# RWKV-7 prompt mixing: from 128-token chunks one at a time to pairs of 64-token chunks as 64x64 tiles

### What is the reference?

```python
def rwkv7(p, shift_prev, S0, lp):
    p_prev = jnp.concatenate([shift_prev[:, None, :].astype(dt), p[:, :-1]], axis=1)
    xs = p + (p_prev - p) * lp['rwkv_mu']
    r, k, v, w_lo, a_lo, g_lo = _split(xs, [...])
    w = -jax.nn.softplus(-(lp['rwkv_w0'] + jnp.tanh(w_lo) @ lp['rwkv_w2'])) - 0.5
    decay = jnp.exp(-jnp.exp(w.astype(F32)))
    a = jax.nn.sigmoid(lp['rwkv_a0'] + a_lo @ lp['rwkv_a2'])
    g = jax.nn.sigmoid(g_lo) @ lp['rwkv_g2']
    kk = heads(k * lp['rwkv_k_k'])
    kk = kk / jnp.maximum(jnp.sqrt(jnp.sum(kk * kk, -1, keepdims=True)), 1e-12)
    k = k * (1 + (a - 1) * lp['rwkv_k_a'])
    a_vec, b_vec = -kk, kk * a_h

    def step(S, inp):
        r_t, w_t, k_t, v_t, a_t, b_t = inp
        sa = jnp.einsum('bhvk,bhk->bhv', S, a_t)
        S = S * w_t[:, :, None, :] + sa[..., None] * b_t[:, :, None, :] + v_t[..., None] * k_t[:, :, None, :]
        return S, jnp.einsum('bhvk,bhk->bhv', S, r_t)

    S_T, y = lax.scan(step, ...)
    y = head_norm(y, lnx_w, lnx_b, RWKV_GN_EPS)
    bonus = jnp.sum(r_h * k_h * lp['rwkv_r_k'], -1, keepdims=True) * v_h
    out = (y + bonus).reshape(B, T, RWKV_W) * g
```

### What was edited?

- A step of the loop takes two chunks of 64 tokens. A matrix of one chunk and two heads fills the 128 partitions as two 64-row halves; a product is eight matmuls of 64x64 on the two diagonal quarters of the array (`tiles`), and its result is 128 x 256 instead of 128 x 512. With four 16-token blocks to a chunk, Q4, Q2T and Y2 are left out.
- The state is kept transposed and scaled to the next chunk's middle (`stm`); the decay is applied in one operation per 64 tokens.
- The inverse of step n is issued between the parts of step n - 1's recurrence.
- Operands (running log-decays, exponentials, A, R, B, K) are computed for all 1024 tokens ahead of the loop, the output gate and the bonus are products over 512 tokens, and head norm, gate and bonus are applied to 1024 tokens after the loop. GpSimd's copies in the loop are gone.
- The loops over the two layers and over the chunks are written out on each engine.

```diff
-                  ("rk", 4), ("qn", 1), ("kn", 1), ("fb", 1)):
+                  ("rk", 4), ("lw", 2), ("lb", 2), ("qn", 1), ("kn", 1), ("fb", 1)):
...
-            with pe.Fori(0, DEPTH) as l:
+            for l in range(DEPTH):
...
-                beside = {2: gates_of_first, 3: gates_of_second, 4: key_norms}
+                beside = {2: gates_of_first, 3: gates_of_second, 4: key_norms, 5: gates_of_output, 7: first_bonus}
...
+                def g_rows(m):
...
+                    for a in range(2):
+                        last = mm(ps[:, 6 + a, :], lora[64:P, P * m:P * m + P], xs[64:P, 6, 512 * a:512 * a + 512])
...
+                def bonus(m):
...
+                    for a in range(2):
+                        last = mm(ps[:, 6 + a, :], blk[:, :], xs[:, m, 512 * a:512 * a + 512])
...
+                rows2 = (slice(0, HD), slice(HD, P))
+
+                def tiles(bank, lhsT, rhs):
+
+                    for q in range(4):
+                        for r in rows2:
+                            last = mm(ps[r, bank, HD * q:HD * q + HD], lhsT[r, q, :], rhs[r, q, :])
+                    return last
...
+                def scores(c, name):
...
+                    for q in range(4):
+                        j, m = q // 2, q % 2
+                        t = HD * (2 * c + j)
+                        for r in rows2:
+                            if name == "L":
+                                last = mm(ps[r, 1, HD * q:HD * q + HD], ar[r, m, 2 * c + j, 0:HD], bk[r, 0, m, t:t + HD])
+                            else:
+                                last = mm(ps[r, 0 if name == "Lab" else 2, P * q:P * q + P], bk[r, 0 if name == "Lab" else 1, m, t:t + HD], ar[r, m, 2 * c + j, :])
...
+                def power(c, name):
...
+                    if name == "D4":
+                        pe.wait_ge(*dv("Lrk"))
+                        pe.wait_ge(*ac("D2T"))
+                        IV_PE.mark(tiles(0, sl[7], sl[6]), iv_pe, "D4")
+                        IV_PE.mark(tiles(1, sl[6], sl[7]), iv_pe, "D4T")
+                        IV_PE.mark(tiles(2, sl[6], sl[8]), iv_pe, "Z2")
+                    if name == "D8":
+                        pe.wait_ge(*ac("D4T"))
+                        IV_PE.mark(tiles(3, sl[5], sl[4]), iv_pe, "D8")
+                        pe.wait_ge(*dv("Z2"))
+                        IV_PE.mark(tiles(4, sl[4], sl[8]), iv_pe, "Z3")
...
+                def u_rows(c, j):
+
+                    pe.wait_ge(*rw_of(c)[0](f"x{j}"))
+                    for m in range(2):
+                        for r in rows2:
+                            last = mm(ps[r, 5, 256 + HD * m:256 + HD * m + HD], tt[r, 2 * j + m, :], x0[r, m, :])
+                    RW_PE.mark(last, rw_pe, f"U{j}")
...
+                for c in range(NTT):
+                    n = c + 1
+                    more_ = n < NTT
+                    if more_:
+                        scores(n, "Lab")
+                        scores(n, "L")
+                    x_rows(c, 0)
+                    if more_:
+                        scores(n, "Lk")
+                    y_rows_early(c, 0)
+                    if more_:
+                        power(n, "D2")
+                    u_rows(c, 0)
+                    state_early(c, 0)
+                    if more_:
+                        power(n, "D4")
+                    state(c, 0)
+                    if more_:
+                        power(n, "D8")
+                    x_rows(c, 1)
+                    if more_:
+                        power(n, "Z4")
+                    y_rows_early(c, 1)
+                    u_rows(c, 1)
+                    if more_:
+                        inverse(n, "Q")
+                    state_early(c, 1)
+                    state(c, 1)
+                    if more_:
+                        inverse(n, "Q2")
+                        turned(n, "V")
+                        inverse(n, "Y1")
+                        turned(n, "B")
+                        inverse(n, "TT")
+                        turned(n, "K")
...
+                over_heads(0, mixB[:, 0, 0:T], "mu0")
+                over_heads(1, mixB[:, 1, 0:T], "mu1")
+                fox_q_third(l, J_FQ, 0)
                 for m in range(2):
...
+                    pe.wait_ge(pq_act, PQ_ACT.at(l, f"sq{m}"))
+                    over_heads(m, xs[:, m, 0:T], f"va{m}")
                 fox_q_third(l, J_FQ, 1)
...
+                om_(v.memset(zr, 1.0), "zr")
...
+                for m in range(2):
+                    om_(v.tensor_tensor_scan(cumt[m], zr, sw[:, m, 0:T], 0.0, ALU.mult, ALU.add), f"cs{m}")
...
+                    om_(v.scalar_tensor_tensor(ar[:, m, :, 0:HD], chunked(kk_, m), -1.0, pe65[m][:, :, 0:HD], ALU.mult, ALU.mult), f"A{m}")
+                    om_(v.tensor_tensor(ar[:, m, :, HD:P], chunked(xs, m), pe65[m][:, :, 1:], ALU.mult), f"R{m}")
+                    om_(v.tensor_tensor(k2(bk[:, 0, m, :]), chunked(bv, m), c65[m][:, :, 1:], ALU.mult), f"B{m}")
+                    om_(v.tensor_tensor(k2(bk[:, 1, m, :]), chunked(xs, 2 + m), c65[m][:, :, 1:], ALU.mult), f"K{m}")
...
+                def state_scaled(c, j):
...
+                    RW_DVE.mark(v.tensor_tensor(stm, ps[:, 7, 0:P].rearrange("p (m d) -> p m d", m=2),
+                                                ff[:, :, 2 * c + j].unsqueeze(2).to_broadcast((P, 2, HD)), ALU.mult), rw_dve, f"s{j}")
...
+                    qm(v.scalar_tensor_tensor(y, two(2 * m), -1.0 / HD, y, ALU.mult, ALU.add), f"yc{m}")
...
+                    qm(v.scalar_tensor_tensor(y, y, col("lw", m), xs[:, m, 0:T], ALU.mult, ALU.mult), f"n{m}")
...
-                with a.Fori(0, NTT) as c:
...
+                for m in range(2):
+                    on((op_dve, OP_DVE.at(l, f"rel{m}")))
+                    OP_ACT.mark(act(pe65[m], c65[m], ACT.Exp, scale=-KAPPA), op_act, f"pe{m}")
+                    OP_ACT.mark(act(c65[m], c65[m], ACT.Exp, scale=KAPPA), op_act, f"pi{m}")
...
```

More of the change, by code:

```diff
@@ L178, in build @@
         prB = 7 * PW + 7 * XW
-        m_d, m_n, m_dt, m_u, m_ui = (region((wdf, WM + P * i), P) for i in range(5))
+        m_d, m_n, m_dt, m_u, m_ui = (region((wdf, WM + HD * i), HD) for i in range(5))
+        ident2 = region((wdf, WM + 5 * HD), HD)
         rows = region((wdf, 640), 3, RW)
@@ L185, in build @@
+        x0, us2 = (region((big, XW * 4 + 4 * HD * 2 + P * i), 2, HD) for i in range(2))
+        xw = xT[:, :, :].rearrange("p a b -> p (a b)")
+        ar = region((xw, 0), 2, 2 * NTT, P)
+        bk = region((xw, 4 * T), 2, 2, T)
+        c65 = [region(b, 2 * NTT, HD + 1) for b in ((sil, 0), (big, prB))]
+        pe65 = [region(b, 2 * NTT, HD + 1) for b in ((sil, 2 * NTT * (HD + 1)), (big, prB + 2 * NTT * (HD + 1)))]
+        stout = region((big, prB + 1536), 2, P)
         f0 = prB + 2560
-        st = region((big, f0), 2, HD)
@@ L187, in build @@
-        stm = region((big, f0 + 128), 2, HD)
+        stm = region((big, f0), 2, HD)
+        zr = region((big, 6 * XW), T)
+        cumt = [b[:, 0:T] for b in (region((sil, 2 * NTT * (HD + 1)), 2 * NTT * (HD + 1)), region((big, prB + 2 * NTT * (HD + 1)), 2 * NTT * (HD + 1)))]
         small = region((big, f0 + 256), 96)
-        kpos, kneg, fmid, cbon, stats, mv, rstd = (small[:, a:b] for a, b in
-            ((0, 2), (2, 4), (4, 6), (8, 12), (12, 36), (36, 44), (44, 48)))
+        mid, fm_, ff = (region((big, f0 + 352 + 4 * NTT * i), 2, 2 * NTT) for i in range(3))
@@ L191, in build @@
+        assert f0 + 352 + 12 * NTT <= mixB0 - NT
+        cbon, stats, mv, rstd = (small[:, a:b] for a, b in ((8, 12), (12, 36), (36, 44), (44, 48)))
+        rkc = small[:, 50:52]
         kac = small[:, 48:50]
[L192 to L197, removed]
         c0 = 6 * XW
         km = region((big, c0), XW)
-        pinv = region((big, c0), 2, P)
@@ L656, in _ @@
             pool.dma_start(ptab[:, :], I["page_table"].rearrange("b j -> (b j)").unsqueeze(0)).then_inc(table_in, 16)
-            with pool.Fori(0, DEPTH) as l:
+            for l in range(DEPTH):
                 pool.wait_ge(evac[0], l * HALF + 1)
@@ L683, in _ @@
                                        shout[:, m, 1:]).then_inc(shift_out, 16)
[L685 to L697, removed]
+                pool.wait_ge(pr_dve, PR_DVE.at(l, "xs5"))
                 pool.dma_start(nat[0:HD].rearrange("v b (h k) -> v (b h) k", h=RH),
@@ new lines, in inverse @@
+                def inverse(c, name):
+                    dv, ac = iv_of(c)
+                    if name == "Q":
+                        pe.wait_ge(*dv("Z4"))
+                        IV_PE.mark(tiles(1, sl[8], sl[0]), iv_pe, "Q")
+                        IV_PE.mark(tiles(2, sl[0], sl[8]), iv_pe, "QT")
+                        for q in range(4):
+                            for r in rows2:
+                                last = mm(ps[r, 3, HD * q:HD * q + HD], sl[8][r, q, :], ident2[r, :])
+                        IV_PE.mark(last, iv_pe, "M")
+                    if name == "Q2":
+                        pe.wait_ge(*ac("Q"))
```

(210 more changed lines are left out.)

490 lines of the change are left out of this document (206 added, 284 removed).

### What did one profiled run look like?

The page is one execution under the profiler, slowest core; times in us unless marked ns, Lnnn a source line. Parts: engine busy times, 40 slices in busy tenths (PEclk is TensorE's granted clock), DMA queues, the critical chain, the costliest instruction groups (busy, mean ns, idle before and its releaser), DMA issues.

```text
span 4400.2 us, 58099 instructions
## 1 busy us (share of the span) xinstructions
PE 4099.8 (93%) x21754; PEld 3061.5 (70%) x21754; DVE 1383.6 (31%) x2997; ACT 664.5 (15%) x1307; POOL 293.6 (7%) x518
## 2 busy tenths in 40 slices
PE   8888999988899999999998889999889899999998
PEld 5677668765457888866656776778555588887665
DVE  3344322334224333300043442233442333332000
ACT  2222101244100000000022221013431000000000
POOL 1000000220200000000010000003211000000000
PEclk9998999998899999999998899999989899999998
DMA  4300020122721111121123001101335111112111
GB/s 126 25 0 0 15 59 25 51 76 87 260 68 29 48 38 48 42 79 40 33 75 14 0 0 31 49 24 47 118 120 203 49 48 38 48 38 85 40 46 52
DMA packets 277958, 250.05 MB, mean 57 GB/s; under 512 B 24636, under 2 KB 237696, under 8 KB 276496
## 3 DMA queue, kind: packets, MB, share of 16 engines
q1 hardware_dynamic: 244400, 144.89, 13.2%
q0 software_dynamic: 33376, 102.70, 7.0%
HBM read 214.70 MB, written 32.83 MB: 56 GB/s over the span
## 4 chain that ended last, share of the span: by engine, by line
PE 82%; DVE 7%; issue 6%; POOLq 2%; POOL 1%; ACT 1%; DMA 0%; DVEq 0%; ACTq 0%
PE ps L858 78%; PE ps L862 4%; POOL big L758 1%; POOLq L757 1%; POOLq L758 1%; DVE hT L2294 0%; DVE hT L1677 0%; DVE big L1899 0%; ACT wd L2638 0%; DVE big L1907 0%; DVE big L1869 0%; DVE big L1871 0%; DVE big L1862 0%; DVE big L1867 0%; DVE big L1865 0%
## 5 line engine op out<-in xcount | busy, mean ns | idle before, releaser
L858 PE MATMUL ps<-hT,ring 128*128 128x352 f32 (+1 forms) x3712 | 1067.5, 438 | 12.2 <-DVE hT L2294 6.1
L858 PEld LDWEIGHTS ps<-hT,ring 128*128 128x128 f32 x3712 | 708.8, 193 | 317.8 <-issue 25.6
L858 PE MATMUL ps<-big,wd 128*128 128x352 f32 (+3 forms) x2576 | 700.2, 431 | 9.7 <-DVE big L1869 7.2
L858 PEld LDWEIGHTS ps<-big,wd 128*128 128x128 f32 (+2 forms) x2576 | 455.0, 189 | 250.4 <-issue 16.1
L858 PE MATMUL ps<-xT,ring 128*128 128x264 f32 x1408 | 345.6, 389 | 11.5 <-DVE xT L2322 11.5
L858 PEld LDWEIGHTS ps<-xT,ring 128*128 128x128 f32 x1408 | 269.5, 192 | 58.8 <-DVE xT L2322 12.3
L858 PE MATMUL ps<-hT,wd 128*128 128x264 f32 (+1 forms) x1184 | 275.0, 410 | 0.0
L858 PEld LDWEIGHTS ps<-ring,hT 128*128 128x128 f32 (+1 forms) x2304 | 259.9, 183 | 16.1 <-issue 13.5
L858 PE MATMUL ps<-ring,hT 128*128 128x128 f32 (+1 forms) x2304 | 265.1, 275 | 2.6 <-ACT xT L2517 2.6
L858 PE MATMUL ps<-big 128*128 128x128 f32 (+5 forms) x1492 | 216.7, 306 | 23.9 <-DVE big L1871 7.7
L858 PEld LDWEIGHTS ps<-hT,wd 128*128 128x128 f32 (+1 forms) x1184 | 204.7, 183 | 38.5 <-DVE hT L2230 2.8
(11 more groups left out here) (380 smaller groups left out, 3849.9 us busy)
## 6 DMA issues: line engine op xcount, KB each, us to landing
ring<-in_w_in SPq DMA_DIRECT2D x60, 512.0 KB, 3.8
ring<-in_w_gate SPq DMA_DIRECT2D x44, 512.0 KB, 4.5
ring<-in_w_up SPq DMA_DIRECT2D x44, 512.0 KB, 4.1
wd<-in_w_down SPq DMA_DIRECT2D x16, 1408.0 KB, 7.0
x_kept<-xT POOLq DMA_DIRECT2D x32, 528.0 KB, 4.2
xT<-x_kept POOLq DMA_DIRECT2D x32, 528.0 KB, 10.3
big<-in_cache_fox_k SPq DMA_DIRECT2D x48, 256.0 KB, 4.5
big<-in_cache_fox_k POOLq DMA_DIRECT2D x48, 256.0 KB, 5.0
```

What stands on the lines that cost most here:

```text
L858: return pe.matmul(out, lhsT, rhs, start=start, stop=stop, skip_group_check=True)
```

### How long did it take before?

| | |
|---|---|
| times of three runs, us | 4421.76, 4411.36, 4413.91 (median 4413.91) |
| span of the profiled execution, us | 4400.2 |
| busy share of the span: PE, PEld, DVE, ACT, POOL | 93%, 70%, 31%, 15%, 7% |
| mean granted TensorE clock, whole span | 0.954 |
| 205 to 445 us (inside the first layer's chunk loop): PE busy, DVE busy, ACT busy, us of 240 | 200.3, 112.3, 63.5 |
| mean granted TensorE clock in that stretch | 0.89 |
| chain that ended last: PE, DVE, issue | 82%, 7%, 6% |

### What did the forecast say?

It took one dependent chain of TensorE products and evictions as the bound; 327 us a layer becoming 204 us saves 123 us, 246 us in all: 4168 us; table loads and loop turns, some 10 us a layer, give 4150 us, range 4070 to 4250.

### Did it help?

Change in run time: -7.2%.

The changed kernel took 4098.85 us (median of four, 4089.35 to 4102.96) against 4413.56 us: ratio 0.9278 [0.9263, 0.9292], 314.7 us less. The prediction, 4150 us in a range of 4070 to 4250, had 263.6 us less.

What follows compares the result with a forecast made beforehand.

Steps and rivals of the forecast that it cites:

- The chain of turns as the bound: Old RWKV chunk: TensorE and one evicting engine alternate, 2.03 us a turn, nothing beside; about 1.5 us after the change.
- The step: New loop, two 64-token chunks: about 13 inverse turns, 20 us, plus 2 us for the recurrence, 22 us; seven steps 154 us.
- The recurrence: State's recurrence in a new loop step: sits in the gaps of the next step's inverse, adding 2 us.
- The first inverse: Start of each layer's new loop: the first inverse runs alone and takes 20 us.
- The last recurrence: End of each layer's new loop: the recurrence left after the seven steps takes 8 us.
- The batches: Outside the loop: some 16 VectorE operations, 21 us, 12.6 us in idle time, plus norm and bonus products; charged 22 us a layer.
- The old loop: Old kernel's prompt RWKV loop: eight chunks of 40.92 us a layer, 327 us, against 204 us after the change.
- Table loads and loop turns: Old kernel's per-chunk table loads, loop turns and their restarts: their removal saves some 10 us a layer more.
- The way to the other side: New loop: small tiles don't overlap, TensorE's clock falls, a step takes about 42 us, total near 4430 us; slower 0.03.

### Why was the prediction right, and where its terms were off?

**The main cause.** A chunk of the prompt's RWKV was a chain of turns, each a product of four heads and its eviction with nothing beside it. Products and evictions half as wide make a turn 1.29 us instead of 2.03 us, and 64-token chunks need fewer turns; with the norm gone from between the scores and their masks, the way from the first scores to the evicted inverse fell from 35.9 us (8.1 + 27.8) to 13.8 us (2.2 + 11.6) when nothing overlaps it. Shortening the turns alone, by making the chain for two of the four heads in the old kernel, brought 125 us of the 315 us. Other parts alone: writing out the loops in the old kernel brought 39 us, leaving out the norm in its loop 41 us, and undoing the overlap of inverse and recurrence in the new one cost 40 us. These don't add up to the whole, and nothing says that they should: each was taken from another state of the kernel. What the smaller number of turns and the operands' move out of the loop bring by themselves was not separated.

**The clock is part of the gain, and no run separates it.** Over the 320 us of the old loop in the first layer the mean granted clock was 0.88, so that TensorE stood at its lower level (1.2 GHz) for some 75 us; in the steps of the new loop it was 1.00. A chunk with a mean clock of 0.95 (3.4 us at the lower level) took 36.8 us, one with 0.87 (10.2 us) took 40.9 us. By an estimate from these two, a microsecond at the lower level cost about 0.6 us, which makes some 40 us a layer. Leaving the norm out of the old loop raised the clock only from 0.89 to 0.92, and shortening its turns alone lowered it to 0.83, so neither of them by itself explains the 1.00.

**The chain of turns as the bound: right.** The prediction read one chunk as turns of 2.03 us and forecast 1.5 us; 1.29 us was measured with inverse and recurrence in series. In the new loop the chain is no longer the only bound: TensorE is busy for 15.3 of a step's 16.2 us.

**The step, forecast at 22 us: too long, the largest miss.** It measured 16.21 us, 40 us a layer over seven steps. The forecast was 13 turns of 1.5 us for the inverse and 2 us for the recurrence beside it. The recurrence was right: the inverse alone takes 13.8 us, and a step with the recurrence laid into it takes 2.4 us more. The inverse was too long for two reasons. A product's 16 records take 0.68 us and not 0.9 us, which was twice the 0.45 us that eight records with 64 columns took in the old kernel. That doubles the time in which the last record runs out, too, though it comes once: in the old kernel four such records took 0.34 us, so that four more cost 0.11 us, eight more would cost 0.22 us, and 16 in all 0.67 us.

```profile
433.54 0.34 PE L858 MATMUL ps<-sil 128*64 128x64 f32 x4
```

And 13.8 us hold 10.7 turns of 1.29 us, not 13. That records on the two diagonal quarters of the array run at the same time was taken for granted by the forecast, and it held: two start in 58 ns, 16 in 0.46 us. With the order changed so that neighbours share a quarter, a step took 18.53 us.

**The first inverse, forecast at 20 us: 43.6 us in the first layer, 47.8 us in the second.** This took back 24 and 28 us of those 40. Its own chain needs 15.8 us. The rest goes with eight stores of 4-byte elements (the shift rows) that the kernel issues just ahead of the loop. Without these stores the kernel took 4041.0 us, 58 us less; moving the load of the sample states, which follows these stores, into the loop changed next to nothing (4091.4 us, the same ratio to before). The reading that fits the traces is that the stores held up the DMA engines through which the code comes: with them one block of instructions arrived in 32.5 us, without them six. The old kernel issues the same stores, and there a 512 KB load landed after 27.2 us. Yet at the start of its loop no wait for "issue" was longer than 1.5 us, with its loops written out the longest was 6.4 us, and in the changed kernel it is 17.1 us. This speaks for both together, the stores and a loop that uses up more code in less time. The Trainium skill's page Runtime: NRT & Kernel Launch (Instruction fetch mechanics) says that instructions come by DMA in 16 KiB blocks and that this is mostly hidden. The block size agrees (169 packets, 2.77 MB, in the larger of the two instruction queues); beside the stores it was not hidden. Whether the old kernel, too, would gain without the stores was not tried.

**The last recurrence, forecast at 8 us: 5.2 us** (from the end of the last inverse's eviction, 336.97 us, to that of the output, 342.18 us).

**The batches, forecast at 22 us a layer: 18.7 us** (6.4 us ahead of the loop, 12.3 us behind it). Since the first scores came only 2.1 us later than before, the net cost was 14.4 us.

**The old loop, taken as eight chunks of 40.92 us, 327 us: too long by 7 us in the first layer, right in the second.** It ran from 177.71 to 497.90 us, 320 us, and from 2342.09 to 2669.44 us, 327 us. The chunk that was read is one of the longest, with some 10 us at half the clock; others had less of it. Timeline of the kernel before:

```profile
247.48 0.69 DVE L1871 TENSOR_TENSOR big<-ps,big 128x512 f32<-128x512 f32 x1 [1.34 <-PE ps L858]
...
284.29 0.69 DVE L1871 TENSOR_TENSOR big<-ps,big 128x512 f32<-128x512 f32 x1 [1.34 <-PE ps L858]
```

That chunk took 36.8 us, at a mean clock of 0.95. **Table loads and loop turns, credited with 10 us a layer on top:** counted twice as far as they lie in the loop, since a chunk's 40.92 us held them already. Between the first layer's sample states and the second layer's first scores 8 us went.

**The way to the other side** was that tiles don't overlap and the clock falls. Neither happened in the steady loop: neighbours overlap, and the clock granted there is 1.00.

So the forecast's mechanism stands, and that its total came within 51 us is partly luck. The loop with its batches was forecast to give 123 us a layer; up to the eviction of the sample states the profiles show 143 us in the first layer (509.58 to 366.20 us) and, with the 8 us between, 300 us by the same place in the second (2681.08 to 2380.91 us). Steps forecast 6 us too long, seven times a layer, and batches forecast 8 us too dear would have put the total further off, had the first inverse not been too short by 24 to 28 us a layer for a reason that the forecast did not contain, and had one saving not been counted twice. Without those stores, with the stall gone, the measured 4041.0 us lie below the range's 4070. The last 15 us up to the 315 us lie in the executions: the old kernel's profiled one, with a span of 4400.2 us, was some 12 us shorter than its median time.

### What carries over to other kernels?

In a chain of products and evictions, time a turn rather than an engine's busy share, and ask what narrows both halves of it: here 64-token chunks, laid out as block-diagonal tiles on separate quarters of the array, cut the eviction from 0.69 to 0.42 us and the product from 1.16 to 0.68 us, with neighbours alternating quarters. Check more than one turn of a loop before multiplying one by a count, and do not double a duration that ends with a run-out. Before a stretch of written-out, dense code, try moving stores of tiny elements away, and look for "issue" and "remote" waits on several engines at once: here they went with code that had not arrived.

### What was not expected of the hardware?

Eight stores of 4-byte elements (some 32 KB in all) delayed the DMA traffic issued after them: a 512 KB load landed after 33.6 us and, in the kernel without them, after 3.7 us; the load of the sample states after 37.3 us instead of 6.3 us, and instructions with them. Whether it is the size of the elements that does this was not tried; the run only left the stores out. And records on different quarters of the array pass each other: with a product's records on one quarter ordered ahead of those on the other, the first record on the second quarter started 0.26 us into the product, ahead of the last three of the first quarter, and the second half of the product and the start of the next one started in alternation (258.61, 258.67 and 258.72 us, for one).
